# Turning the unrolled head, round and block loops of a four-layer decoder trunk into loops that the engines run, and moving one state update in VectorE's program

## What was changed

Two things change. The Python loops that wrote out each retention head, attention round and LRU block become loops that the engine itself runs (`Fori`), on all five engines; the first head, round or block is mostly still written out, since it differs, and a few last ones too. VectorE loops over all four heads. Only SyncE's program of the first retention layer, which issues DMAs, stays unrolled. Inside such a loop the index is a register: the value of a wait and the offset of a dynamic slice are computed from it, and a link of VectorE's chain waits for a constant plus an offset that grows by a fixed count in each iteration. The other change is on VectorE in a retention head: the update of the state (`St`) for a block now stands ahead of that block's `rsqrt`, instead of behind the decay products that follow it. The arithmetic is the same.

```diff
     def __init__(self, eng, sem):
-        self.eng, self.sem, self.n = eng, sem, 0
+        self.eng, self.sem, self.n, self.off = eng, sem, 0, 0
 
...
         ins.then_inc(self.sem, 1)
-        self.eng.wait_ge(self.sem, self.n)
+        self.eng.wait_ge(self.sem, self.n + self.off)
+
+    def loop(self, i, start, per):
+
+        self.at, self.per = self.n, per
+        self.off = (i - start) * per
+
+    def done(self, rounds):
+        assert self.n - self.at == self.per, (self.n - self.at, self.per)
+        self.n = self.at + self.per * rounds
+        self.off = 0
...
         RTR = 26
+        RCH = 8 * 11 + 11
         SUP_AT = {21: (0, 1), 22: (2, 3), 28: (4,), 29: (5,), 30: (6,), 31: (7,)}
...
             sp.dma_start(rsel, A["c_sel"][:, P + 8:P + 16]).then_inc(r_sel, 16)
-            for h in range(RH - 1):
-                head(h)
-                weights(h + 1, (0, 1))
+            if lay == 0:
+                for h in range(RH - 1):
+                    head(h)
+                    weights(h + 1, (0, 1))
+            else:
+                with sp.Fori(0, RH - 1) as h:
+                    head(h)
+                    weights(h + 1, (0, 1))
             head(RH - 1)
...
             head(0, True)
-            for h in range(1, RH):
+            with pe.Fori(1, RH) as h:
                 head(h, False)
...
             head(0, True)
-            for h in range(1, RH):
+            with act.Fori(1, RH) as h:
                 head(h, False)
...
             ch.link(nc.vector.memset(qz, 0.0))
-            for h in range(RH):
+            with dve.Fori(0, RH) as h:
                 unit, raw, n1, n8, ntr = ret_places(lay, h)
                 n2 = Pos(2 * RH * (lay // 3), h, 2)
+                ch.loop(h, 0, RCH)
                 for s in range(36):
...
                         r = t - 1
+                        dve.wait_ge(r_st, done(n8.at(r)))
+                        if r == 0:
+                            dve.wait_ge(r_S_st, n1.at(0) * 16 + 16)
+                            nc.vector.tensor_copy(St[:, 0, :], SB0[:, :])
+                            nc.vector.tensor_copy(St[:, 1, :], SB1[:, :]).then_inc(r_su, 1)
+                        else:
+                            dve.wait_ge(r_su, prior(n8.at(r)))
+                            nc.vector.scalar_tensor_tensor(St[:, 0, :], St[:, 0, :], gamC, SB0[:, :], ALU.mult, ALU.add)
+                            nc.vector.scalar_tensor_tensor(St[:, 1, :], St[:, 1, :], gamC, SB1[:, :], ALU.mult,
+                                                           ALU.add).then_inc(r_su, 1)
                         dve.wait_ge(r_sq, done(n8.at(r)))
...
                                                 ALU.mult).then_inc(r_qd, 1)
-                    if 0 <= t - 1 < NBLK:
-                        r = t - 1
-                        dve.wait_ge(r_st, done(n8.at(r)))
-                        if r == 0:
-                            dve.wait_ge(r_S_st, n1.at(0) * 16 + 16)
-                            nc.vector.tensor_copy(St[:, 0, :], SB0[:, :])
-                            nc.vector.tensor_copy(St[:, 1, :], SB1[:, :]).then_inc(r_su, 1)
-                        else:
-                            dve.wait_ge(r_su, prior(n8.at(r)))
-                            nc.vector.scalar_tensor_tensor(St[:, 0, :], St[:, 0, :], gamC, SB0[:, :], ALU.mult, ALU.add)
-                            nc.vector.scalar_tensor_tensor(St[:, 1, :], St[:, 1, :], gamC, SB1[:, :], ALU.mult,
-                                                           ALU.add).then_inc(r_su, 1)
                     for b in SUP_AT.get(s, ()):
...
                           .then_inc(r_fo, 1)
+            ch.done(RH)
...
-            def __init__(self, i, proj, attn):
+            def __init__(self, i, proj, attn, dyn):
                 self.i, self.proj, self.attn = i, proj, attn
...
                 def pos(base, per):
-                    return Pos(base + per * i)
+                    return Pos(base, i, per) if dyn else Pos(base + per * i)
                 self.unit = pos(UNIT_AT[1], 4)
...
 
-        def diff_rounds(body, then=None):
-            body(Round(0, True, False))
+        def diff_rounds(eng, body, ch=None, then=None):
+            body(Round(0, True, False, False))
             if then is not None:
                 then()
-            for i in range(1, DH):
-                body(Round(i, True, True))
-            body(Round(DH, False, True))
+            with eng.Fori(1, DH) as i:
+                if ch is not None:
+                    ch.loop(i, 1, DCH_PER)
+                body(Round(i, True, True, True))
+            if ch is not None:
+                ch.done(DH - 1)
+            body(Round(DH, False, True, False))
...
             sp.wait_ge(page_cp, 16 * 2 * NS * PAGES)
-            body(Round(0, True, False))
-            for i in range(1, DH - 1):
-                body(Round(i, True, True))
-            body(Round(DH - 1, True, True), True)
-            body(Round(DH, False, True))
+            body(Round(0, True, False, False))
+            with sp.Fori(1, DH - 1) as i:
+                body(Round(i, True, True, True))
+            body(Round(DH - 1, True, True, False), True)
+            body(Round(DH, False, True, False))
             out_sp(sp, 1, wout, UNIT_AT[1] + 32, RAW_AT[1] + 32, [(4, 0)], diff_stage_wait, loaded=2,
...
-            diff_rounds(body)
+            diff_rounds(pe, body)
             out_pe(pe, 1, UNIT_AT[1] + 32, [(4, 0)], LAST == 1)
...
-            diff_rounds(body, then=lam)
+            diff_rounds(act, body, then=lam)
             out_act(act, 1, UNIT_AT[1] + 32, RAW_AT[1] + 32, [(4, 0)], LAST == 1, beside={8: lru_setup_act})
+
+        DCH_PER = 27
...
-            diff_rounds(body, then=lam)
+            diff_rounds(dve, body, ch, then=lam)
             out_dve(dve, ch, 1, UNIT_AT[1] + 32, [(4, 0)], LAST == 1, 0.5, beside={8: lru_setup_dve})
...
-            for i in range(0, LRU_B // 2 - 1):
+            with sp.Fori(0, LRU_B // 2 - 1) as i:
                 block_pair(i * 2, True)
...
             block(1, 1, 0)
-            for i in range(1, LRU_B // 2):
+            with pe.Fori(1, LRU_B // 2) as i:
                 block(i * 2, 0, i)
...
             block(0, True)
-            for n in range(1, LRU_B - 1):
+            with act.Fori(1, LRU_B - 1) as n:
                 block(n)
...
-            for n in range(0, LRU_B - 1):
+            with dve.Fori(0, LRU_B - 1) as n:
+                ch.loop(n, 0, LCH_PER)
                 block(n)
+            ch.done(LRU_B - 1)
             clear_sums(dve, ch, 2)
```

More of the change, by code:

```diff
@@ L1114, in ret_pool @@
             head(0, range(1, RU_IN))
-            for h in range(1, RH):
+            with pool.Fori(1, RH) as h:
                 head(h, range(RU_IN))
@@ L1757, in diff_pool @@
             head(0, range(1, 4))
-            for h in range(1, DH):
+            with pool.Fori(1, DH) as h:
                 head(h, range(4))
@@ L1933, in lru_act @@
             out_act(act, 2, LU + LRU_IN, LU + LRU_IN, [(6, 0), (7, KT)], LAST == 2, beside={5: tail, 8: states}, begun=True)
+        LCH_PER = 9
         def lru_setup_dve(dve, ch):
@@ L2043, in lru_pool @@
             block(0, (1,))
-            for n in range(1, LRU_B - 1):
+            with pool.Fori(1, LRU_B - 1) as n:
                 block(n, (0, 1))
```

## The program it belongs to

```python
RET_HEADS, RET_DK, RET_DV, RET_CHUNK = 4, 256, 512, 128

def retention_chunk(S0, qkv, lg):
    q, k, v = qkv
    ...
    s = jnp.einsum('bihd,bjhd->bhij', q, k) * decay
    o = jnp.einsum('bhij,bjhv->bihv', s, v)
    ...
    o = o + jnp.einsum('bihd,bhdv->bihv', q, S0) * q_dec[None, :, :, None]
    ...
    S = jnp.exp(C * lg)[None, :, None, None] * S0 + jnp.einsum('bjhd,bjhv->bhdv', k * k_dec[None, :, :, None], v)
    return S, o

def retention_branch(h, S0, w_in, w_out):
    q, k, v, g = jnp.split(h @ w_in, [RET_QK, 2 * RET_QK, 2 * RET_QK + RET_V], axis=-1)
    ...
    S, o = lax.scan(lambda S, c: retention_chunk(S, c, lg), S0.astype(jnp.float32),
                    (to_chunks(q), to_chunks(k), to_chunks(v)))
    o = rms_norm(o).reshape(B, T, RET_V).astype(h.dtype)
    return (o * jax.nn.silu(g)) @ w_out, S
```

## Baseline

| | |
|---|---|
| time, median of 3 runs | 3280.77 us (3279.73 to 3281.04) |
| the profiled execution's own time | 3279.73 us |
| its span in the trace | 3277.9 us |
| instructions in the trace | 50860 |
| TensorE (PE) busy | 3150.1 us, 96% |
| VectorE (DVE) busy | 1359.8 us, 41% |
| ScalarE (ACT) busy | 1197.6 us, 37% |
| GpSimd (POOL) busy | 560.3 us, 17% |
| chain that ended last, by engine | PE 85%, DVE 7%, ACT 3%, issue 2%, DMA 2% |

### Its profile

How to read it: one execution, slowest core, us unless ns; L and a number is a source line. 1 busy time by engine, 2 the same in 40 slices (tenths; PEclk the granted TensorE clock), 3 DMA queues, 4 the chain that set the end, 5 groups by cost and what they waited for, 6 DMA issues and landing times.

```text
span 3277.9 us, 50860 instructions
## 1 busy us (share of the span) xinstructions
PE 3150.1 (96%) x19786; PEld 2806.0 (86%) x19786; DVE 1359.8 (41%) x3416; ACT 1197.6 (37%) x2501; POOL 560.3 (17%) x432
## 2 busy tenths in 40 slices
PE   6999999999998999999979899989899999999999
PEld 5979798887997888888859899979797979898799
DVE  3241513226344444444445677753524151322631
ACT  3232323223234555554543555532323232322421
POOL 1112021110211111011101222322111211111021
PEclk8999999999999999999989999989999999999999
DMA  5848586676323444444453122232144242424632
GB/s 168 251 151 248 167 241 195 205 247 202 128 60 115 142 139 149 149 142 142 149 185 93 34 63 64 63 108 60 44 128 125 86 149 89 145 83 157 218 126 81
DMA packets 529297, 450.24 MB, mean 137 GB/s; under 512 B 24802, under 2 KB 464098, under 8 KB 529058
## 3 DMA queue, kind: packets, MB, share of 16 engines
q1 hardware_dynamic: 422978, 325.24, 32.0%
q10 hardware_dynamic: 106080, 121.74, 10.9%
HBM read 348.05 MB, written 165.97 MB: 157 GB/s over the span
## 4 chain that ended last, share of the span: by engine, by line
PE 85%; DVE 7%; ACT 3%; issue 2%; DMA 2%; SPq 0%; POOL 0%; ACTq 0%; DVEq 0%
PE psum L285 21%; PE psum L286 21%; PE psum L287 21%; PE psum L918 3%; PE psum L914 3%; PE psum L1321 2%; PE psum L1348 2%; DVE Hl L325 2%; PE psum L910 2%; DVE hraw L369 2%; PE psum L893 1%; PE psum L1337 1%; DVE hraw L419 1%; PE psum L1860 1%; PE psum L1391 1%
## 5 line engine op out<-in xcount | busy, mean ns | idle before, releaser
L285 PE MATMUL psum<-Hh,Wh 128*128 128x384 f32 (+1 forms) x4896 | 1634.7, 334 | 84.7 <-DVE Hl L325 27.3
L286 PE MATMUL psum<-Hl,Wh 128*128 128x384 f32 (+1 forms) x4896 | 1575.8, 322 | 0.0
L287 PE MATMUL psum<-Hh,Wl 128*128 128x384 f32 (+1 forms) x4896 | 1575.2, 322 | 0.0
L285 PEld LDWEIGHTS psum<-Hh,Wh 128*128 128x128 f32 x4896 | 931.9, 190 | 137.5 <-issue 50.6
L241 POOL TENSOR_TENSOR Wl<-wraw,Wh 128x512 fp32r<-128x512 f32 (+1 forms) x416 | 531.7, 1299 | 2521.0 <-ACT Wh L232 2519.9
L286 PEld LDWEIGHTS psum<-Hl,Wh 128*128 128x128 f32 x4896 | 933.0, 191 | 6.2 <-issue 0.3
L287 PEld LDWEIGHTS psum<-Hh,Wl 128*128 128x128 f32 x4896 | 930.7, 190 | 0.0
L232 ACT ACTIVATE Wh<-wraw 128x512 fp32r<-128x512 f32 (+1 forms) x416 | 235.3, 616 | 266.6 <-PE psum L287 150.4
L427 DVE TENSOR_TENSOR xT<-psum,xT 128x384 f32<-128x384 f32 x168 | 86.3, 514 | 293.2 <-PE psum L287 292.5
L318 ACT ACTIVATE Hh<-hraw 128x384 fp32r<-128x384 f32 (+1 forms) x252 | 116.5, 489 | 145.3 <-DVE hraw L419 74.2
L973 ACT ACTIVATE hraw<-psum 128x384 f32<-128x384 f32 (+1 forms) x96 | 44.0, 458 | 315.3 <-PE psum L287 315.3
(11 more groups left out here) (200 smaller groups left out, 2864.9 us busy)
## 6 DMA issues: line engine op xcount, KB each, us to landing
wraw<-in_ret_w_in SPq DMA_DIRECT2D x96, 512.0 KB, 4.3
scratch_kc<-in_cache_kt SPq DMA_DIRECT2D x64, 512.0 KB, 6.4
scratch_vc<-in_cache_vt SPq DMA_DIRECT2D x64, 512.0 KB, 6.8
arena<-in_state_ret ACTq DMA_DIRECT2D x64, 512.0 KB, 7.0
out_ret_state_sample<-arena ACTq DMA_DIRECT2D x64, 512.0 KB, 5.1
arena<-scratch_kc SPq DMA_DIRECT2D x64, 512.0 KB, 4.3
arena<-scratch_vc SPq DMA_DIRECT2D x64, 512.0 KB, 4.4
scratch_on<-arena ACTq DMA_DIRECT2D x78, 256.0 KB, 2.4
```

The costliest lines, as they stand in the source:

```text
L285: nc.tensor.matmul(out, hi, xh, start=(k == 0), stop=False)
L286: nc.tensor.matmul(out, hi, xl, start=False, stop=False)
L287: last = nc.tensor.matmul(out, lo, xh, start=False, stop=(k == kt - 1))
```

## A guess before measuring

The prediction took TensorE, busy for 96% of the span, as the bound. It added 29 us for the late scaled block, 56 us for register work and 20 us for waits and jumps: 105 us, 3386 us, range 3305 to 3500 us.

## Measured

The kernel now needs 1.7% more time.

The changed kernel takes 3334.94 us (3330.94 to 3338.69, 4 runs) against 3280.90 us of before: 1.0173 of it, with a 95% interval of 1.0155 to 1.0191. The profiled execution has a span of 3335.8 us, 57.9 us longer than before.

The account below looks back on a forecast made before the run.

Parts of the forecast that it names:

- where TensorE would come to wait: Retention steps, output transposes: the root waits for state matmuls and both updates, so the scaled block comes 1.1 us late.
- how often: Retention steps: a third of 64 lose 1.1 us behind a short chunk, the others about 0.1 us; about 29 us.
- 56 us for register work in the root: VectorE's root in retention steps: two register instructions of 0.04 us per each of eleven links, 0.9 us a step, all exposed.
- strongest rival: Whole kernel: sequencers compute registers while engines work, the scaled block is mostly in time; 3281 us, within 0.2% given 0.07.
- 20 us on waits and jumps: Attention and LRU layers: waits and jumps back of the loops cost 20 us, a figure that no profile row prices.
- The sum: Whole kernel: all terms of the predicted loss together, 105 us, giving 3386 us.

## Afterwards

### Why the prediction of a loss was right, and its sum too large

**The main causes.** The change costs 54 us (3280.90 to 3334.94 us, ratio 1.0173). Two places in the retention layers make 45 us of the 58 us that the trace is longer. One is that the state update was put ahead of the root of a block's norm: 21.4 us, sixteen waits of TensorE that add 1.34 us each on average. With only this move made in it, the kernel before took 3296.61 us, 1.0059 of its time or 19 us more, and with the move taken out of the changed kernel a loss of 1.73% became 1.10% (3311.66 us). The other is the jump back at the end of TensorE's loop over the retention heads: 23.5 us at four turns. With these loops written out again, and all other loops kept, 1.73% became 1.05% (3313.79 us). With both undone 0.42% is left (3295.33 us), so the two add up. What is left lies mostly in the attention layer.

**Right: where TensorE would come to wait.** The prediction said that TensorE is the bound at 96% busy, that only what it waits for counts, and that the early update makes the root wait for the state matmuls and both updates. The trace shows just this: the updates, then the root, and TensorE idle for 1.13 us until ScalarE has scaled the block. The lateness was put at 1.1 us behind a short chunk (264 tokens); 1.13 us of idle time was measured there.

**Nearly right: how often.** The prediction took a third of 64 steps at 1.1 us and 0.1 us for all others, 29 us in sum. Sixteen steps waited, two in each head, and lost 1.34 us each; the steps behind long chunks did not wait at all. Nor did block 0 of a head, the third step behind a short chunk: there sixteen more matmuls (1.92 us) stand between its state matmuls and the transposes, and its scaled block came 0.94 us early in the first head of the loop. That is 21.4 us: the mechanism held, the count was off.

**Wrong: 56 us for register work in the root.** The prediction added two register instructions of 0.04 us to each of eleven links of the root, all exposed. The links are 0.19 us apart before and after. The sequencer does its register operation (0.04 us) while the operation before it is still running (0.15 us), and only then meets the wait. TensorE's sequencer too ran ahead: its semaphore and register instructions grew from 1159 to 1942, and outside the places named here its matmuls kept their pace. With the update put back and all loops kept, no wait for the scaled block was left, so the term should have been zero. The prediction's strongest rival was that sequencers compute registers while the engines work. It was right to name it, but the rival went on to a total of no loss, which the early update alone rules out.

**Missed: the turn of the long loop.** The prediction put 20 us on waits and jumps in the attention and LRU layers; these layers lost 11.7 and 2.5 us. It put nothing on jumps in the retention layers, where they cost most: 5.2, 2.6, 7.7 and 8.0 us. TensorE's body of one head is 2322 instructions long, and its taken branch lasts 3.9 to 5.1 us; in the second layer a gap of 3.2 to 3.4 us follows one instruction behind it. With 1441 (attention) and 653 (LRU) instructions the branch lasts 0.2 us. With the body cut to 1170 instructions by leaving out two of the three products, all four branches lasted 0.22 to 0.24 us. During the slow branches the trace shows 16 KB blocks being fetched on TensorE's instruction queue, and in the retention loops they are fetched throughout; while the attention loop turned, none was, from 1147.6 to 1695.5 us. The whole count of blocks agrees: 159 in the kernel before, 117 with all loops but TensorE's two in retention, 128 with these too. The attention and LRU loops save fetches; the retention loops cost 11.

The Trainium skill, "Runtime: NRT & Kernel Launch", section "Instruction fetch mechanics", states that TensorE's instruction buffer has 128 KiB, 2048 instructions, filled in blocks of 16 KiB, and that a taken branch to a target outside its window must wait for a fetch of it. The trace fits that size with 2322 instructions slow and 1441 fast, but two of the four jumps over 1746 instructions were slow too, so a body below 2048 is not safe by that. The same section speaks of a window of two blocks; TensorE jumped back over 1441 instructions, more than five blocks of 256, in 0.21 us, so for TensorE the measurement decides against that.

**What stays open.** With one of the three products left out of heads 1 to 3, the body has 1746 instructions, and the branch took 0.22 to 0.25 us in the first retention layer and 4.2 to 4.3 us in the second. The place of the body among the blocks may explain that. On its first pass through the body TensorE's queue fetched six blocks in the first layer, and no more until 752.8 us, behind the loop; in the second layer it fetched seven, and then the blocks anew at each turn. This points to the place and does not show it, as no run moved the body. What makes the second gap behind the jump stays open as well. The 12 us of the attention layer were seen and not isolated: TensorE's idle time ahead of one group of transposes rose from 8.4 to 15.4 us. ScalarE's wait for the store of an earlier gate chunk rose from 29.7 to 36.4 us in this layer. In the kernel with only the update moved and no loops the layer lost nothing (-3.7 us), with loops it lost 3.0 to 12.0 us.

The sum was 105 us and 54 us were measured. The two largest errors had opposite signs, 56 us too much for the root and 24 us too little for the turns, and partly cancelled: that the forecast was not further off is luck.

### What to carry to other kernels

Before a loop of the engine replaces unrolled code, count the instructions of its body on each engine: on TensorE bodies of up to 1441 instructions turned in 0.2 us, the body of 2322 was fetched again at each turn, and on the engine that sets the end this was a stop of 2.3 to 5.5 us, with a slow clock behind three of the four. Register work for waits and offsets cost nothing in the chain where the sequencer did it while an instruction ran. When two pieces of work on an engine off the critical path change places, look for the one that the bound engine waits for next, and compare its slack step by step: here 1.3 us of slack became 1.1 us of waiting in a step behind a short chunk.

### What the runs showed of the hardware that was not expected

- A taken branch on TensorE lasted 0.21 to 0.25 us with bodies of 653, 1170 and 1441 instructions, and 3.9 to 5.1 us with 2322; in one layer a second gap of 3.2 to 3.4 us followed one instruction later. With 1746 it lasted 0.22 to 0.25 us in one layer and 4.2 to 4.3 us in the other.
- Of the four stops at these turns in the changed kernel, the granted clock stayed at 1.00 after the one of 2.3 us, averaged 0.83 over the 9.8 us behind the one of 3.3 us and 0.66 over the 10 us from 2950 us, in which the one of 5.2 us ended, and was at 0.50 for 13 matmuls after the one of 5.5 us.
- A register operation on the sequencers of VectorE, ScalarE and TensorE took 0.03 to 0.05 us (medians of each kind) in the trace and did not widen the 0.19 us between dependent operations of VectorE.
